# Squares of the head norms moved from ScalarE to VectorE, and masked scores and exponentials moved ahead of the split of the values

## What was changed

The square of each head norm is no longer an activation on ScalarE but a product on VectorE, at given places of its order, and the refinement of the head norm keeps its intermediate in `sq` instead of `tmp`. In all three attention loops, the masked scores of step s+2 on VectorE come before the lower half of the finished output, and the exponentials of step s+2 on ScalarE before the upper half.

```diff
@@ ScalarE, mix stage @@
-                def square(name):
-
-                    n = MIX.index(name)
-                    taken(act, at("mix", "lin") + n)
-                    src = raw[(at("mix", "prep") + n) % 2]
-                    act.activation(sq[:, :], src, ACT.Square).then_inc(sem("sq_done"), 1)
...
                 for s in range(STEPS):
                     j, r = divmod(s, QT)
+                    if s + 2 < STEPS:
+                        exponent(st + s + 2, s + 2)
                     if r == 1 and j:
                         upper_values(st + 4 * (j - 1), hi_of(j - 1))
-                    if s + 2 < STEPS:
-                        exponent(st + s + 2, s + 2)
                     if r == 2 and j < 3:
                         take(("qb2", "qb3", "qa0")[j])
-                        square(("qb2", "qb3", "qa0")[j])
...
                     elif r == 3 and j < 3:
                         take(("kb2", "kb3", "qa1")[j])
-                        square(("kb2", "kb3", "qa1")[j])
...
@@ VectorE, mix stage @@
+                def square(name):
+                    taken(dve, lin_of(name))
+                    TT(sq[:, :], raw_of(name), raw_of(name), MUL).then_inc(sem("sq_done"), 1)
+
                 def head_normed(name, dst, g, signal):
                     dve.wait_ge(sem("rs_done"), layer * len(NORMED) + NORMED.index(name) + 1)
-                    mine(TT(tmp[:, :], rs[:, :], rs[:, :], MUL))
-                    mine(STT(tmp[:, :], rstd[:, :], -0.5, tmp[:, :], MUL, MUL))
-                    mine(STT(rs[:, :], tmp[:, :], 1.5, rs[:, :], ADD, MUL))
+                    mine(TT(sq[:, :], rs[:, :], rs[:, :], MUL))
+                    mine(STT(sq[:, :], rstd[:, :], -0.5, sq[:, :], MUL, MUL))
+                    mine(STT(rs[:, :], sq[:, :], 1.5, rs[:, :], ADD, MUL))
                     tell(STT(dst, raw_of(name), g, rs[:, :], MUL, MUL), signal)
...
+                square("ka")
                 head_normed("ka", kaT, v1("kn_a"), sem("normed"))
...
                 index_rotated(2)
+                square("qb0")
                 accumulate(2)
                 index_rotated(3)
                 head_normed("qb0", qT[0], v1("qn_b"), sem("prep_done"))
+                square("kb0")
                 accumulate(3)
...
                 mix_masked(0)
+                square("qb1")
                 mix_masked(1)
                 head_normed("qb1", qT[1], v1("qn_b"), sem("prep_done"))
                 mix_normalised(0)
                 for s in range(STEPS):
                     j, r = divmod(s, QT)
+                    if s + 2 < STEPS:
+                        mix_masked(s + 2)
                     if r == 1 and j:
                         values_of(j - 1)
-                    if s + 2 < STEPS:
-                        mix_masked(s + 2)
-                    if r == 2 and j < 3:
+                    if r == 0 and j < 3:
+                        square("kb%d" % (j + 1))
+                    elif r == 2 and j < 3:
                         turn_values(j + 1)
                     elif s == 12:
                         rotate(sums("r_qa0"), qT[0], qT[0])
+                        square("qa1")
                     elif s == 14:
                         rotate(sums("r_qa1"), qT[1], qT[1])
+                    elif s == 15:
+                        square("qa2")
+                    elif s == 20:
+                        square("qa3")
                     if s + 1 < STEPS:
                         mix_normalised(s + 1)
                     if r == 0 and j < 3:
                         head_normed("kb%d" % (j + 1), kT[(j + 1) % 2], v1("kn_b"), sem("prep_done"))
+                    elif r == 2 and j < 3:
+                        square(("qb2", "qb3", "qa0")[j])
...
@@ second block's attention: ScalarE, then VectorE @@
+                if s + 2 < STEPS:
+                    exponent(st + s + 2, s + 2)
                 if r == 1 and j:
                     upper_values(st + 4 * (j - 1), att2_hi[:, j - 1, :])
-                if s + 2 < STEPS:
-                    exponent(st + s + 2, s + 2)
...
+                if s + 2 < STEPS:
+                    att_masked(s + 2)
                 if r == 1 and j:
                     values_of(j - 1)
-                if s + 2 < STEPS:
-                    att_masked(s + 2)
-                if r == 2 and j < 7:
+                elif r == 2 and j < 7:
                     turn_values(j + 1)
```

More of the change, by code:

```diff
@@ L1433, in _ @@
                 take("ka")
-                square("ka")
                 take("ki")
@@ L1444, in _ @@
                 take("qb0")
-                square("qb0")
                 rectify(2)
@@ L1448, in _ @@
                 head_root("qb0")
-                square("kb0")
                 rectify(3)
@@ L1453, in _ @@
                 take("qb1")
-                square("qb1")
                 exponent(st, 0)
@@ L1458, in _ @@
                 take("kb1")
-                square("kb1")
                 hi_of = lambda j: attb_hi[:, j, :] if j < 4 else atta_hi[:, j - 4, :]
@@ L1475, in _ @@
                         head_root("qa2" if s == 18 else "qa3")
-                        if s == 18:
-                            square("qa3")
                     evacuate(st + s, s)
@@ L1488, in _ @@
                         take("qa2")
-                        square("qa2")
                 for t in range(8):
```

## What the kernel has to compute

```python
def first_block(x, c, positions, ...):
    for l in range(DEPTH):                      # DEPTH = 2
        h = rms_norm(x, g_mix[l]) * (1.0 + sc_m[:, None]) + sh_m[:, None]
        z = h @ w_in[l] + b_in[l]
        qa, ka, va, qi, ki, wi, qb, kb, vb, ga, gb = split_cols(z)
        qa = partial_rope(rms_norm(qa.reshape(b, s_len, N_HEADS_A, HEAD_DIM), qn_a[l]), cos, sin)
        ka = partial_rope(rms_norm(ka.reshape(b, s_len, 1, HEAD_DIM), kn_a[l]), cos, sin)[:, :, 0]
...

def rms_norm(x, g):
    xf = x.astype(jnp.float32)
    y = xf * lax.rsqrt(jnp.mean(xf * xf, axis=-1, keepdims=True) + EPS)
    return (y * g.astype(jnp.float32)).astype(x.dtype)
```

## Baseline

| | |
|---|---|
| time, median of 3 runs | 3562.28 us (3557.55 to 3567.98) |
| profiled execution | 3557.55 us, span 3556.0 us |
| granted TensorE clock, mean | 0.943 |
| TensorE busy | 3142.3 us, 88% |
| VectorE busy | 1547.8 us, 44% |
| ScalarE busy | 1082.5 us, 30% |
| GpSimd busy | 1100.5 us, 31% |
| chain that ended last | TensorE 71%, VectorE 16%, ScalarE 4%, DMA 3%, issue 3% |

### Its profile

One profiled execution on the slowest core, in us unless ns is written; L12 is line 12 of the kernel. 1 busy time (PEld: TensorE's weight loads), 2 busy tenths in 40 slices (PEclk: granted clock), 3 DMA queues, 4 the chain that ended last, 5 costly groups with the idle time before them and its releaser, 6 DMA issues.

```text
span 3556.0 us, 39008 instructions
## 1 busy us (share of the span) xinstructions
PE 3142.3 (88%) x15454; PEld 2417.0 (68%) x15454; DVE 1547.8 (44%) x2496; ACT 1082.5 (30%) x1697; POOL 1100.5 (31%) x539
## 2 busy tenths in 40 slices
PE   4987999999898789999989989788888975999995
PEld 2654877887665467788766767676666744888883
DVE  5676653212367656321123456667774241000003
ACT  3444233223344422422224432223333230000002
POOL 1331343444233034344425534334343401000001
PEclk9998999999999899999999999999899997999997
DMA  5110653433321085343322235233332306888882
GB/s 203 60 48 24 212 167 117 141 109 99 104 62 42 25 317 187 103 142 117 98 82 91 83 124 198 80 101 95 95 95 69 115 12 253 335 334 335 331 330 106
DMA packets 186036, 501.72 MB, mean 141 GB/s; under 512 B 19408, under 2 KB 101456, under 8 KB 175776
## 3 DMA queue, kind: packets, MB, share of 16 engines
q1 hardware_dynamic: 162048, 415.14, 34.3%
q0 software_dynamic: 13344, 49.84, 3.6%
q10 hardware_dynamic: 10496, 34.71, 2.8%
HBM read 464.36 MB, written 35.29 MB: 141 GB/s over the span
## 4 chain that ended last, share of the span: by engine, by line
PE 71%; DVE 16%; ACT 4%; DMA 3%; issue 3%; POOL 1%; DVEq 0%; ACTq 0%; POOLq 0%; SPq 0%
PE banks L629 17%; PE banks L631 16%; PE banks L630 16%; PE banks L1186 9%; PE banks L1208 4%; PE banks L686 2%; DVE abuf L2279 2%; DMA ring<-in_w_all 2%; PE banks L721 1%; PE banks L711 1%; DVE arena L2024 1%; DVE arena L2023 1%; PE banks L732 1%; DVE abuf L1911 1%; PE banks L692 1%
## 5 line engine op out<-in xcount | busy, mean ns | idle before, releaser
L2519 POOL TENSOR_TENSOR w_lo<-ring,w_hi 128x1024 fp32r<-128x1024 f32 (+2 forms) x379 | 919.8, 2429 | 1493.5 <-ACT w_hi L1301 1493.4
L630 PE MATMUL banks<-h_lo,w_hi 128*128 128x512 f32 x2104 | 839.5, 399 | 0.0
L629 PE MATMUL banks<-hx_hi,w_hi 128*128 128x512 f32 (+2 forms) x1400 | 589.4, 421 | 59.4 <-DVE h_lo L1864 30.6
L631 PE MATMUL banks<-hx_hi,w_lo 128*128 128x512 f32 (+2 forms) x1400 | 559.0, 399 | 0.0
L1301 ACT ACTIVATE w_hi<-ring 128x1024 fp32r<-128x1024 f32 (+2 forms) x379 | 392.6, 1038 | 516.4 <-DMA ring<-in_w_all 495.5
L630 PEld LDWEIGHTS banks<-h_lo,w_hi 128*128 128x128 f32 x2104 | 404.6, 192 | 94.6 <-issue 8.0
L629 PEld LDWEIGHTS banks<-hx_hi,w_hi 128*128 128x128 f32 (+2 forms) x1400 | 272.5, 195 | 160.7 <-issue 76.8
L1186 PE MATMUL banks<-abuf,ring 128*128 128x128 f32 x2944 | 334.4, 276 | 1.1 <-DVE abuf L2470 0.9
L1186 PEld LDWEIGHTS banks<-abuf,ring 128*128 128x128 f32 x2944 | 332.1, 193 | 1.7 <-issue 1.7
L631 PEld LDWEIGHTS banks<-hx_hi,w_lo 128*128 128x128 f32 (+2 forms) x1400 | 270.2, 193 | 61.8 <-issue 0.4
L629 PE MATMUL banks<-hf_hi,w_hi 128*128 128x512 f32 x704 | 278.3, 395 | 14.3 <-DVE h_lo L1864 14.3
(11 more groups left out here) (380 smaller groups left out, 4659.1 us busy)
## 6 DMA issues: line engine op xcount, KB each, us to landing
ring<-in_w_all SPq DMA_DIRECT2D x356, 512.0 KB, 3.7
ring<-in_w_all SPq DMA_DIRECT2D x46, 2048.0 KB, 8.6
arena<-in_w_all SPq DMA_DIRECT2D x27, 2048.0 KB, 9.0
arena<-in_w_all SPq DMA_DIRECT2D x80, 512.0 KB, 5.2
abuf<-in_w_all SPq DMA_DIRECT2D x48, 512.0 KB, 4.7
routed<-abuf POOLq DMA_DIRECT2D x1, 12288.0 KB, 59.3
abuf<-routed POOLq DMA_DIRECT2D x24, 512.0 KB, 8.7
made<-abuf POOLq DMA_DIRECT2D x23, 512.0 KB, 8.1
```

The costliest lines, as they stand in the source:

```text
L629: pe.matmul(bank[0:m, :], upper, hi, start=first, stop=False)
L630: pe.matmul(bank[0:m, :], upper, lo, start=False, stop=False)
L631: return pe.matmul(bank[0:m, :], lower, hi, start=False, stop=last)
L2519: pool.tensor_tensor(w_lo[s][:, 0:n], raw_w[s][:, 0:n], w_hi[s][:, 0:n], ALU.subtract)\
```

## On the chip

Run time went up by 0.65%.

The changed kernel takes 3585.49 us (median of 4 runs, 3581.66 to 3589.97) against 3563.03 us; the ratio is 1.0065 with a 95% interval of 1.0046 to 1.0084. It is slower by 22.5 us. The profiled executions lie further apart, with spans of 3591.0 and 3556.0 us; so the trace tells where time went, and the medians how much.

A forecast was written before the change was run, and what follows sets the result against it. VectorE was taken to bound the first half of the mix steps, TensorE the rest; 4 + 3 + 2 = 9 us a layer, 18 for two, plus 0 to 2 in the second block, less 3, gave 3578 us, range 3559 to 3599.

The forecast's parts named there:

- VectorE would wait some 2.0 us at a boundary: Head boundaries: after the masked scores VectorE waits for two exponentials and the upper half, 0.72 + 0.72 + 0.58 = 2.0 us.
- the start of TensorE's values at a boundary of the late heads: Later heads, mix stage: values come near 340.2 instead of 337.52 us; about 1 us left at each of four boundaries.
- the order would cost 3 + 4 - 2 = 5 us a layer: Mix stage: 3 us at three VectorE-bound boundaries, 4 us at four later ones, minus 2 us from earlier masked scores.
- what the earlier masked scores give back: Later heads of the mix stage: masked scores ahead of the lower half return 2 us a layer.
- what the late upper half costs: Mix stage, per layer: waiting for the upper half behind two exponentials costs 3 us at three boundaries, 4 us at four later.
- It took TensorE as their limit: First block, from 345 us on: TensorE is the limit, busy 75.86 of 80.00 us.
- the second block would hide the order behind its products: Second block's attention, TensorE busy 213.48 of 230.00 us: the new order costs only 0 to 2 us.
- the squares would cost 4 us a layer as VectorE's time: VectorE-bound first half of the mix steps: eight squares of 0.69 us make 5.5 us a layer, counted as 4.
- a shorter ScalarE queue would return 3 us: Evacuations on ScalarE: with a shorter queue ahead of them, 3 us are taken off the total.
- The rival, 3550 us by earlier masked scores and hidden squares: Whole kernel: squares and waits hide, masks release scores 0.7 us sooner at some twenty boundaries; about 3550 us; faster: chance 0.10.
- the squares hide in VectorE's idle time, its other condition: First half of the mix steps: squares and waits fall into VectorE's idle 42.7 of 150.00 us, as the rival needs.

## Afterwards

### Why the time was predicted right, and two of its terms were not

**The main cause is one swap on ScalarE.** At each boundary between head pairs in the three attention loops, the upper half of the finished output now stands behind two exponentials, and these wait for the masked scores. VectorE cannot make the lower half, and TensorE cannot start the values of the next pair in that bank. In the changed kernel VectorE sat idle 2.07 us before the lower half at such a boundary and TensorE's values waited 3.24 us, where they had waited 0.58 us. With this swap alone undone in the changed kernel the ratio to the kernel before went from 1.0065 to 0.9965, so it costs 0.0100 x 3563 = 36 us. Without the squares the same step is 39 us: 1.0069 with both engines' order changed, 0.9959 with VectorE's alone. The traces place 28.9 and 28.4 us of it between the first and the last scores of the three loops; the rest lies outside them and was not isolated. There are 21 such boundaries (7 in each loop), so 28.9 us make 1.4 us for each, as much as two exponentials of this size take (0.72 and 0.70 us).

**The forecast of 3578 us (3559 to 3599) held: 3585.49 us, slower as forecast.** The loss was larger than the 16 us forecast, 22.5 us. That it came so near is in part luck, as two errors of opposite sign met (below).

**That VectorE would wait some 2.0 us at a boundary** for two exponentials and an upper half was right: the trace shows 2.07 us. Right too was the start of TensorE's values at a boundary of the late heads, forecast near 340.2 us: in the changed kernel they start at 352.06 us, with the scores ahead of them 11.88 us later than before (346.67 against 334.79), which is 340.18 on the old scale. The transposes behind them start 6.75 us after those scores, where they had started 5.98 us after them: 0.8 us a boundary left, where about 1 us was forecast.

**That the order would cost 3 + 4 - 2 = 5 us a layer, and 0 to 2 us in the second block,** was the step that failed. The order alone cost 25 us (ratio 1.0069), in the mix stages alone 13 us (1.0035). Between the first and the last scores it cost 6.0 and 7.8 us in the two layers and 4.7 us in the second block. Two terms in it were mis-sized, with opposite signs:
- what the earlier masked scores give back, put at 2 us a layer: VectorE's order alone made the kernel 14 us faster (0.9959). Of this 6.1 us (layer 1) and 5.5 us (layer 2) were won from step 15 to step 31, and 0.6 and 2.0 us lost before. The forecast counted 0.69 us a boundary, the lower half alone, but at a late boundary VectorE had also sat idle 1.40 us for the upper half ahead of it. The mask came 1.3 us earlier with VectorE's order changed, and the transposes behind it 1.3 us earlier too.
- what the late upper half costs, put at 3 us in the first half of the steps and 4 us in the second of each layer: ScalarE's swap cost 4.0 and 7.5 us in layer 1, 4.0 and 7.3 us in layer 2 (both engines' order against VectorE's alone).

For the late heads these errors all but cancel: 4 - 2 = 2 us a layer was forecast, and 1.4 and 1.8 us were measured. The forecast had also read the wrong stretch for them. It took TensorE as their limit by its 75.86 busy of 80.00 us from 345 us on, but the last scores of layer 1 stand at 349.5 us. In the late steps themselves TensorE was busy 65.65 of 84.00 us and VectorE 58.47, so neither set the pace alone:

```profile
core 0: us, PE busy (x) PEld busy (x) DVE busy (x) ACT busy (x) POOL busy (x), PEclk, DMA share, GB/s
...
266.00:350.00 84.00, 65.65 (x366) 41.19 (x366) 58.47 (x168) 40.18 (x102) 9.12 (x5) 0.80 0.08 26
```

**That the second block would hide the order behind its products** was wrong. From first to last scores its attention took 5.0 us more in the changed kernel. The steps up to 23 lost 2.4 us of that and steps 23 to 31 2.6 us; by the program few products are left there between the scores, but no run shows that this is why.

**That the squares would cost 4 us a layer as VectorE's time** was about right. Moved alone they cost 6 us (1.0021), and a product of the same shape that nobody reads, put at the same places, cost the same (1.0018). Between the first and the last scores of the three loops they cost 6.2 us alone, 6.1 us on top of VectorE's new order and 6.6 us on top of the full new order. So the costs add: 28.4 us for ScalarE's swap, less 9.9 for VectorE's order, plus 6.2 for the squares make 24.7 us, and the changed kernel's loops took 25.1 us more. The medians of whole runs do not show this. The order alone is as slow as the whole change (1.0069 and 1.0065), but an interval of 0.002 to either side is 7 us, more than the squares cost.

**That a shorter ScalarE queue would return 3 us** is not seen: with VectorE given a product and the squares left on ScalarE the kernel took 3568.17 us, with the squares moved 3567.25 us, so taking them off ScalarE, which is busy 30% of the span, gave nothing clear of noise.

**The rival, 3550 us by earlier masked scores and hidden squares,** named a gain that exists: with ScalarE's old order the rest of the change takes 3550.69 us. It did not come because ScalarE's order was changed with it. That the squares hide in VectorE's idle time, its other condition, was not seen: they cost 6 us.

What stays open: from the last scores of layer 1 to the first of layer 2 the changed kernel lost 8.4 us in its trace and the kernel with the order alone 12.3 us, though nothing is changed there but the end of the stage. All kernels lost some there against the profiled execution of the kernel before (3.3 to 13.2 us; the 13.2 in the kernel that is faster than it by 15 us), so part is that execution; the rest was not isolated. Nor is it settled where the second block's order costs its time: the two ratios of 1.0069 and 1.0035 put it at 12 us, with intervals of 5 us and more to either side, and the traces show 6 us of it between the first and the last scores (4.7 us lost with it, 1.2 us won without it).

### What to carry to other kernels

When a result is split between two engines (an upper half here, a lower half there) and frees a bank, look at the first engine's queue: work put ahead of its half delays the other engine, and then whoever wants the bank. Change such an order on one engine at a time where the waits allow it. Here the swap gained 14 us on VectorE and, on top of that, the same swap on ScalarE lost 36 us or more; together they looked like one change that is a little slower. (ScalarE's swap alone would have left the two engines waiting for each other.) And compare loop by loop as well as by the whole time: the medians hid whether the 6 us of the squares came on top, and the same instructions in the same loop showed it (6.2, 6.1 and 6.6 us in three settings).

### What the runs showed of the hardware

VectorE's products with two inputs in SBUF stretch when they start while GpSimd is at work. In the gates of the kernel before, VectorE and then GpSimd:

```profile
378.86 0.69 DVE L2100 TENSOR_TENSOR sgs<-sgs,banks 128x512 f32<-128x512 f32 x1 [1.51 <-PE banks L631]
379.65 0.80 DVE L2103 TENSOR_TENSOR arena<-tmp,sgs 128x512 f32<-128x512 f32 x1
...
396.07 2.50 DVE L2103 TENSOR_TENSOR arena<-tmp,sgs 128x512 f32<-128x512 f32 x1
...
377.51 2.40 POOL L2519 TENSOR_TENSOR w_lo<-ring,w_hi 128x1024 fp32r<-128x1024 f32 x1 [6.74 <-ACT w_hi L1301]
...
395.62 2.41 POOL L2519 TENSOR_TENSOR w_lo<-ring,w_hi 128x1024 fp32r<-128x1024 f32 x1 [1.39 <-ACT w_hi L1301]
```

The sum of two SBUF tiles at 396.07 begins 0.45 us after GpSimd's subtraction and takes 2.50 us, ending 0.54 us behind it. The one at 379.65 starts when the subtraction is nearly done; it takes 0.80 us and also ends 0.54 us behind. With GpSimd idle the same line took 0.69 us. The product with one input from a bank, at 378.86, starts and ends within the subtraction and takes its usual 0.69 us. The Trainium skill ("SBUF — State Buffer", section "Who interferes with whom") says that a VectorE instruction with two SBUF inputs contends with a GpSimd instruction that reads SBUF, and that issue order decides which of the two blocks; these rows, in which VectorE comes second, agree.

A moved square has two inputs in SBUF too. Its median was 692 ns, but seven of the 26 took 1.24 to 2.27 us, together 7.0 us more than seven of 0.69 us. Five of the seven, the longest among them, began behind GpSimd's scaling by the inverse sums and two behind its split of a weight. The longest, in the changed kernel, VectorE and then GpSimd:

```profile
220.70 2.27 DVE L1948 TENSOR_TENSOR roots<-abuf 128x512 f32<-128x512 f32 x1 [0.25 <-ACT abuf L1349]
...
220.53 1.90 POOL L2528 TENSOR_TENSOR abuf<-abuf,rcp 128x1024 f32<-128x1024 f32 x1 [3.96 <-DVE rcp L1901]
```

It ends 0.54 us behind the scaling. A product moved to VectorE thus costs 0.69 us or up to 2.27 us, depending on what GpSimd does at its place. No run here isolates what that added to the loss.
